# Rows shared by the last two expert blocks: matched and added on TensorE instead of through DRAM

**Profiler page.** How to read it: one execution, slowest core, us unless ns; L and a number is a source line. 1 busy time by engine, 2 the same in 40 slices (tenths; PEclk the granted TensorE clock), 3 DMA queues, 4 the chain that set the end, 5 groups by cost and what they waited for, 6 DMA issues and landing times.

```text
span 1727.5 us, 23123 instructions
## 1 busy us (share of the span) xinstructions
PE 1595.0 (92%) x8242; PEld 1303.0 (75%) x8242; DVE 1039.5 (60%) x1240; ACT 763.4 (44%) x800; POOL 568.3 (33%) x464
## 2 busy tenths in 40 slices
PE   7999999999999999995999994799999999999991
PEld 6888777777877788883788883678887877777771
DVE  5211355655655334435355556788888888888873
ACT  4210233332332422114221212577777777777762
POOL 2320353443553404320001102234434434544524
PEclk9999999999999999997999996799999999999995
DMA  6222333332230414327333352799999999999974
GB/s 219 98 98 79 116 110 99 101 91 65 87 97 32 134 51 145 128 80 285 110 122 121 121 192 89 291 357 369 369 368 365 371 367 369 375 367 369 378 273 171
DMA packets 111953, 346.73 MB, mean 201 GB/s; under 512 B 16059, under 2 KB 44907, under 8 KB 86160
## 3 DMA queue, kind: packets, MB, share of 16 engines
q1 hardware_dynamic: 101312, 327.08, 51.7%
q0 software_dynamic: 10576, 18.78, 4.2%
HBM read 301.90 MB, written 65.87 MB: 213 GB/s over the span
## 4 chain that ended last, share of the span: by engine, by line
PE 25%; DMA 14%; POOL 5%; DVE 4%; issue 4%; ACT 2%; SPq 1%; POOLq 0%; ACTq 0%; DVEq 0%
DMA x_nat<-h_mid,gather_at 6%; DMA we_raw<-in_w_experts 5%; PE banks_ffn L1777 2%; PE banks_ffn L1779 2%; PE banks_ffn L1778 2%; DVE we_lo L1937 2%; PE banks_ffn L1285 2%; PE banks_ffn L1287 2%; PE banks_ffn L1286 2%; POOL x_mid L2020 2%; PE banks_ffn L1272 2%; PE banks_ffn L1274 2%; PE banks_ffn L1273 2%; PE banks_ffn L1279 1%; PE banks_ffn L1795 1%
## 5 line engine op out<-in xcount | busy, mean ns | idle before, releaser
L1937 DVE TENSOR_TENSOR we_lo<-we_raw,we_hi 128x2048 fp32r<-128x2048 f32 x192 | 432.8, 2288 | 55.4 <-ACT we_hi L1841 52.3
L1841 ACT ACTIVATE we_hi<-we_raw 128x2048 fp32r<-128x2048 f32 x186 | 353.0, 1916 | 87.8 <-PE banks_ffn L1779 69.1
L956 PE MATMUL p_bank<-w_hi,ht_hi 128*128 128x512 f32 x720 | 305.2, 424 | 2.1 <-DVE ht_lo L723 1.6
L958 PE MATMUL p_bank<-w_hi,ht_lo 128*128 128x512 f32 x720 | 284.2, 395 | 0.0
L957 PE MATMUL p_bank<-w_lo,ht_hi 128*128 128x512 f32 x720 | 283.3, 393 | 0.0
L1777 PE MATMUL banks_ffn<-we_hi,x_hi 128*128 128x512 f32 x512 | 207.3, 405 | 2.9 <-DVE x_lo L1941 2.9
L924 POOL TENSOR_TENSOR beta<-beta,prod 128x512 f32<-128x512 f32 (+3 forms) x120 | 130.8, 1103 | 217.2 <-DVE prod L776 217.2
L1779 PE MATMUL banks_ffn<-we_hi,x_lo 128*128 128x512 f32 x512 | 201.5, 394 | 0.0
L1778 PE MATMUL banks_ffn<-we_lo,x_hi 128*128 128x512 f32 x512 | 200.8, 392 | 0.0
L776 DVE TENSOR_TENSOR_SCAN prod<-keep,prod 128x512 f32<-128x512 f32 (+3 forms) x120 | 128.2, 1097 | 84.7 <-ACT keep L631 78.6
L719 DVE COPY stage<-p_bank 128x512 f32<-128x512 f32 x90 | 61.9, 688 | 172.0 <-PE p_bank L958 171.7
(11 more groups left out here) (315 smaller groups left out, 2737.5 us busy)
## 6 DMA issues: line engine op xcount, KB each, us to landing
we_raw<-in_w_experts SPq DMA_DIRECT2D x192, 1024.0 KB, 11.0
projected<-stage SPq DMA_DIRECT2D x90, 256.0 KB, 2.0
w_raw<-in_w_main SPq DMA_DIRECT2D x80, 256.0 KB, 4.3
gates<-projected SPq DMA_DIRECT2D x9, 1024.0 KB, 5.0
qkvr<-projected SPq DMA_DIRECT2D x9, 768.0 KB, 5.3
o_nat<-mixed SPq DMA_DIRECT2D x9, 512.0 KB, 3.3
x_mid<-x_new SPq DMA_DIRECT2D x9, 512.0 KB, 2.9
h_mid<-h_new SPq DMA_DIRECT2D x9, 512.0 KB, 2.6
```

Source lines behind the costliest of these rows:

```text
L956: pe.matmul(out, ht_hi[:, k, rows], w_hi[:, j], start=(k == 0), stop=False)
L958: last = pe.matmul(out, ht_lo[:, k, rows], w_hi[:, j], start=False, stop=(k == KD - 1))
L1841: act.activation(w_hi[:, j], w_raw[:, j], ACT.Copy).then_inc(high[j], 1)
L1937: dve.tensor_tensor(w_lo[:, j], w_raw[:, j], w_hi[:, j].bitcast(F32), ALU.subtract).then_inc(split[j], 1)
```

**Old kernel.**

- Time, median of 3: 1732.13 us
- The profiled execution's own time: 1729.2 us
- Its span: 1727.5 us
- TensorE busy: 1595.0 us, 92%
- VectorE busy: 1039.5 us, 60%
- ScalarE busy: 763.4 us, 44%
- GpSimd busy: 568.3 us, 33%
- DMA, last two of 40 slices: 9 and 4 tenths
- Granted TensorE clock, 1700 to 1727.5 us: 0.50

**Reference program.**

```python
def rms_norm(x, gain):
    xf = xf * lax.rsqrt(jnp.mean(xf * xf, axis=-1, keepdims=True) + RMS_EPS)
...
    yb = lax.map(run_block, (xb, block_e)).reshape(P, h.shape[1])   # blocks of 128 slots, one expert each
    y_sorted = yb[dest] * expert_w.reshape(A)[order][:, None]
    return jax.ops.segment_sum(y_sorted, tok_sorted, num_segments=T)  # each frame: two slots
...
    x = x + hier_moe(h2, ...)
...
    y_prompt = rms_norm(yp, norm_final_gain)
    y_sample = rms_norm(ys, norm_final_gain)
```

**Modification.** Slots 0 are no longer written back. Both blocks' rows are gathered at once from x_mid. A 128 x 128 matrix `same` tells which slot of block `end - 2` has the frame of which slot of block `end - 1`: the frame numbers are spread over columns, transposed on TensorE and compared on VectorE. ScalarE moves the weighted rows of block `end - 2` out of PSUM, TensorE multiplies them by `same`, and VectorE adds the product to slots 1. Slots 0 whose frame is in both blocks get an address out of bounds for their final scatter. The sample's tile is loaded, normed and stored first. Mean and epsilon move from GpSimd to ScalarE (the square's scale, and a copy with a bias). The final scatters to the sample's output wait for the sample tile's store alone, those to the prompt's output for the prompt tiles' stores, and no scatter waits for another.

```diff
         gate_up(pe, end - 1, rows_next=None)
+        link.spread_rows(pe, banks[:, 7, 0:P])
         down(pe, end - 2)
         turn_hidden(pe, end - 1)
-        pe.wait_ge(link.slots_added, 1)
+        link.shared_rows(pe, y_out, turn_x)
         down(pe, end - 1, (G0, U0), 1, moved=False)
...
         open_gate(act, end - 1)
-        for t in range(4):
-            link.square_rows(act, t)
+        for o in range(2):
+            link.square_rows(act, o)
+        move_y(act, end - 2, done=link.prev_moved)
         hidden_high(act, end - 1)
-        for t in range(4, 6):
-            link.square_rows(act, t)
+        for o in range(2, 5):
+            link.square_rows(act, o)
         link.square_slots(act, 0)
-        for t in range(6, TILES):
-            link.square_rows(act, t)
+        for o in range(5, TILES):
+            link.square_rows(act, o)
         link.square_slots(act, 1)
...
         low_part(dve, U0, end)
-        for t in range(2):
-            link.norm_rows(dve, t)
+        link.match_slots(dve, banks[:, 7, 0:P])
+        link.norm_rows(dve, 0)
         hidden_low(dve, end - 1)
-        dve.wait_ge(d_used, end * 2)
-        link.add_slots(dve, 0, y)
-        for t in range(2, 6):
-            link.norm_rows(dve, t)
+        link.add_prev(dve)
+        for o in range(1, 5):
+            link.norm_rows(dve, o)
+        link.add_shared(dve, turn_x)
         link.norm_slots(dve, 0)
-        for t in range(6, TILES):
-            link.norm_rows(dve, t)
+        link.norm_rows(dve, 5)
         dve.wait_ge(d_used, end * 2 + 2)
-        link.add_slots(dve, 1, y)
+        link.add_last(dve, y)
+        link.norm_rows(dve, 6)
         link.norm_slots(dve, 1)
+        for o in range(7, TILES):
+            link.norm_rows(dve, o)
...
+    ORDER = (SAMPLE, *range(SAMPLE))
...
     def square_of(act, order, x, column, h=P):
-        if order:
-            act.wait_ge(squared, order)
-        act.activation(square[0:h], x, ACT.Square, accum_out=stat[0:h, 0, column:column + 1]).then_inc(squared, 1)
+        act.activation(square[0:h], x, ACT.Square, scale=D ** -0.5, accum_out=stat[0:h, 0, column:column + 1]).then_inc(
+            squared, 1)
+        act.wait_ge(squared, order + 1)
+        act.activation(stat[0:h, 1, column:column + 1], stat[0:h, 0, column:column + 1], ACT.Copy, bias=EPS).then_inc(meaned, 1)
...
+    def match_slots(dve, spread_t):
+        chain = lists.chain
+        dve.wait_ge(spread_turned, 1)
+        dve.tensor_scalar(same[:], spread_t, number[:, 0:1], None, ALU.is_equal).then_inc(matched, 1)
+        dve.wait_ge(matched, 1)
+        chain.link(dve.tensor_reduce(twice[:], same[:], X, ALU.max))
+        chain.mark(dve.tensor_copy(only[:, 1:2], number[:, 1:2]))
+        chain.link(dve.scalar_tensor_tensor(only[:, 0:1], twice[:], float(NOWHERE), number[:, 0:1], ALU.mult, ALU.add))
+        dve.tensor_copy(at_prompt[:], only[:]).then_inc(placed, 1)
...
+    def spread_rows(pe, spread_t):
+        pe.wait_ge(listed, 3)
+        pe.transpose(spread_t, spread[:], s.ident[:]).then_inc(spread_turned, 1)
+
+    def shared_rows(pe, y_prev, out):
+        pe.wait_ge(matched, 1)
+        pe.wait_ge(prev_moved, 1)
+        wide = out.rearrange("p k c -> p (k c)")
+        for n in range(D // N):
+            last = pe.matmul(wide[:, n * N:(n + 1) * N], same[:], y_prev[:, n * N:(n + 1) * N], start=True, stop=True)
+        last.then_inc(shared_done, 1)
+
+    def add_prev(dve):
+        dve.wait_ge(slots_in[0], 16)
+        dve.wait_ge(prev_moved, 1)
+        dve.tensor_tensor(x_slots[0], x_slots[0], link.y_out, ALU.add).then_inc(prev_added, 1)
+
+    def add_shared(dve, shared):
+        dve.wait_ge(slots_in[1], 16)
+        dve.wait_ge(shared_done, 1)
+        dve.tensor_tensor(x_slots[1], x_slots[1], shared.rearrange("p k c -> p (k c)"), ALU.add).then_inc(shared_added, 1)
+
+    def add_last(dve, y):
+        dve.wait_ge(shared_added, 1)
+        dve.scalar_tensor_tensor(x_slots[1], y[:], weight[:, 1:2], x_slots[1], ALU.mult, ALU.add).then_inc(last_added, 1)
...
     def root(pool, order, column, h=P):
-        pool.wait_ge(squared, order + 1)
-        pool.tensor_scalar(stat[0:h, 1, column:column + 1], stat[0:h, 0, column:column + 1], 1.0 / D, EPS, ALU.mult,
-                           ALU.add).then_inc(meaned, 1)
         pool.wait_ge(meaned, order + 1)
...
         gather_slots(0)
-        for t in range(4):
-            root_rows(pool, t)
-        pool.wait_ge(slots_added, 1)
-        for t in range(TILES):
-            pool.wait_ge(x_in[t], 16)
-        pool.indirect_dma_start(io["x_mid"], bass.IndirectOffsetOnAxis(ap=at[:, 0:1], axis=0), x_slots[0], None,
-                                bounds_check=last_frame, oob_is_err=False).then_inc(slots_back, 16)
-        for t in range(4, 6):
-            root_rows(pool, t)
-        pool.wait_ge(slots_back, 16)
         gather_slots(1)
+        for o in range(5):
+            root_rows(pool, o)
         root(pool, SQUARES["slots0"], TILES)
-        for t in range(6, TILES):
-            root_rows(pool, t)
+        for o in range(5, TILES):
+            root_rows(pool, o)
+        pool.wait_ge(placed, 2)
+        pool.wait_ge(sample_rows, 16)
+        pool.wait_ge(slots_normed, 1)
+        store_slots(0, io["y_sample"][0], at_sample, last_sample)
         root(pool, SQUARES["slots1"], TILES + 1)
-        pool.wait_ge(stored, 16 * TILES)
-        pool.wait_ge(slots_normed, 1)
-        store_slots(0, io["y_prompt"][0], at, last_prompt, prompt_stored)
-        store_slots(0, io["y_sample"][0], at_sample, last_sample, sample_stored)
         pool.wait_ge(slots_normed, 2)
-        pool.wait_ge(prompt_stored[0], 16)
-        store_slots(1, io["y_prompt"][0], at, last_prompt, prompt_stored)
-        pool.wait_ge(sample_stored[0], 16)
-        store_slots(1, io["y_sample"][0], at_sample, last_sample, sample_stored)
+        store_slots(1, io["y_sample"][0], at_sample, last_sample)
+        pool.wait_ge(prompt_rows, 16 * SAMPLE)
+        store_slots(0, io["y_prompt"][0], at_prompt, last_prompt)
+        store_slots(1, io["y_prompt"][0], at_prompt, last_prompt)
```

More of the change, by code:

```diff
@@ L1869, in hidden_high, with move_y @@
         act.activation(a_hi[:], turn_a[:], ACT.Copy).then_inc(a_high, 1)
-    def move_y(act, i, first=False):
+    def move_y(act, i, first=False, done=None):
         act.wait_ge(d_used, i * 2 + 4)
@@ L1874, in move_y @@
             act.wait_ge(y_scattered, i * 16)
-        act.activation(y_out, y[:], ACT.Copy, scale=share[:, bass.ds(i, 1)]).then_inc(y_moved, 1)
+        act.activation(y_out, y[:], ACT.Copy, scale=share[:, bass.ds(i, 1)]).then_inc(done or y_moved, 1)
     def block_act(act, i, before=True, y_before=True, first_y=False, more=True, first_down=False):
@@ L2046, in final @@
 def final(nc, s, io, sb, sem, link):
-    rows = [link.x_second] + [s.place(nc, f"x_final{t}", [P, D], F32, 8 * N + (t - 1) * D)[:] for t in range(1, TILES)]
+    ORDER = (SAMPLE, *range(SAMPLE))
+    rows = [link.x_second] + [s.place(nc, f"x_final{o}", [P, D], F32, 8 * N + (o - 1) * D)[:] for o in range(1, TILES)]
     x_slots, out_slots = [link.m_b[:], link.x_nat], [link.h_new[:], link.y_out]
@@ L2051, in final @@
     stat = sb("stat_final", [P, 3, TILES + 2])
-    at, at_sample, weight = sb("slot_at", [P, 2], I32), sb("slot_at_sample", [P, 2], I32), sb("slot_weight", [P, 2])
-    number, prompt = sb("slot_number", [P, 2]), sb("slot_prompt", [P, 2])
+    at, at_prompt, at_sample = sb("slot_at", [P, 2], I32), sb("slot_at_prompt", [P, 2], I32), sb("slot_at_sample", [P, 2], I32)
+    weight, number, only, shifted = (sb("slot_weight", [P, 2]), sb("slot_number", [P, 2]), sb("slot_only", [P, 2]),
+                                     sb("slot_shifted", [P, 2]))
@@ L2054, in final @@
+    spread, same, twice = sb("slot_spread", [P, P]), sb("slot_same", [P, P]), sb("slot_twice", [P, 1])
     gain_in = sem("gain_final_in")
[L2055 to L2058, removed]
-    slots_in = [sem(f"x_slots_in{w}") for w in range(2)]
@@ L2060, in final @@
[L2060 to L2066, removed]
+    x_in = [sem(f"x_final_in{o}") for o in range(TILES)]
@@ new lines, in final @@
+    squared, meaned, rooted, normed = (sem("squared_final"), sem("meaned_final"), sem("rooted_final"), sem("normed_final"))
+    prompt_rows, sample_rows = sem("prompt_rows_stored"), sem("sample_rows_stored")
+    listed, list_chain, spread_turned = sem("slots_listed"), sem("slot_list_chain"), sem("spread_turned")
+    matched, placed, prev_moved, shared_done = sem("matched"), sem("slots_placed"), sem("prev_moved"), sem("shared_done")
+    slots_in = [sem(f"x_slots_in{w}") for w in range(2)]
+    prev_added, shared_added, last_added, slots_normed = (sem("prev_added"), sem("shared_added"), sem("last_added"),
+                                                          sem("slots_normed"))
@@ L2068, in early_sync, with height @@
+    slots_stored = sem("slots_stored")
```

(83 more changed lines are left out.)

**Effect.** The kernel now needs 0.62% less time.

The changed kernel took 1720.24 us in the median of 5 runs (1719.03 to 1724.56), the kernel before 1732.11 us beside it (5 runs). The ratio is 0.9938, 95% interval 0.9923 to 0.9954: by it 10.7 us less (8.0 to 13.3); the two medians lie 11.9 us apart.

The account below looks back on a forecast made before the run. The prediction took ScalarE's eleven squares with epsilon as the tail's new limit, then power, norms, store and two prompt scatters. The last scatter beginning near 1709.5 to 1710.5 took 7 to 8 us off: 1725.0 us, range 1721.0 to 1730.0.

Parts of the forecast that it names:

- The write-back and second gather leave the chain: Before the last block's add: 5.23 us write-back and second gather go, TensorE sums duplicates; projection starts about 4 us earlier.
- The last block's add moves from 1707.7 to about 1695: On VectorE in the tail: the last block's add, at 1707.72 before, was to run at about 1695.
- ScalarE needs 1.7 us for each square with its epsilon step, and is done near 1699: New limit of the tail: eleven squares, some 1.7 us each with accumulator read and epsilon, done near 1699.
- The multiply-add behind each VectorE norm goes away: On GpSimd in the tail: the multiply-add that sat 1.28 us behind each VectorE norm was to vanish.
- Behind the last square one power and three norms, 3.8 us, to 1704.5: After ScalarE's last square: one power, the slots' norm, then norms 7 and 8, about 3.8 us, to 1704.5.
- Two prompt scatters follow without a wait: After tile 8's store lands near 1708: two prompt scatters, the last beginning near 1709.5 to 1710.5, before 1717.60.
- The other side, loads delayed by both gathers: At the nine final loads: both gathers delay them, last square at 1706 or so, end 1732 to 1733; no separate chance given.

**Why the prediction was right in direction and short in size.**

**The main cause.** Two parts of about equal size make most of the gain: four final scatters in a row became two behind the last store (4.9 us), and the write-back and second gather left the chain (4.2 us). The epsilon step's move adds 2.3 us. Eight kernels, with each of three parts there or not, gave the ratios to the kernel before in this table; the tail is the time from the first load of the final rows to the end of the span, in one profile of each.

| rows summed on TensorE | epsilon on ScalarE | free scatters | ratio (95%) | tail us |
|---|---|---|---|---|
| no | no | no | 1 | 52.0 |
| no | yes | no | 0.9985 (0.9972 to 0.9998) | 49.3 |
| no | no | yes | 0.9967 (0.9952 to 0.9981) | 47.2 |
| yes | no | no | 0.9989 (0.9980 to 0.9999) | 46.7 |
| no | yes | yes | 0.9969 (0.9957 to 0.9982) | 46.2 |
| yes | yes | no | 0.9955 (0.9942 to 0.9968) | 45.8 |
| yes | no | yes | 0.9943 (0.9927 to 0.9960) | 44.4 |
| yes | yes | yes | 0.9938 (0.9923 to 0.9954) | 41.4 |

Mean of the four ratios with a part less the mean of the four without, times 1732 us: the free order of the final scatters 4.9 us, the rows' route (summed on TensorE, no write-back) 4.2 us, the epsilon 2.3 us, each give or take 1.6 us (the intervals taken as independent, though kernels timed together share the runs of the kernel before). Together 11.3 us, beside 10.7 measured. By the tails the same means are 3.7, 4.1 and 1.9 us. Six of the kernels, all but the first two of the table, also load the sample's tile first, match the slots on VectorE and copy the weighted rows on ScalarE; what these do by themselves was not measured and is part of the means.

**Point by point.**

- *The write-back and second gather leave the chain.* Right. With them put back alone the kernel took 1724.69 us (the kernel before 1730.75 us beside it), half of the gain gone, GpSimd waiting 4.0 us for the loads and 4.1 us for the write-back. ScalarE's wait before its last square fell from 15.1 to 0.7 us. Two readings behind this step were too simple. Of the 15.1 us, 4.3 were not the gather's: its rows had landed at 1703.4 (1698.49 and 4.9 us), and the last add ran at 1707.72, behind norms that came as GpSimd's pairs let them. And TensorE's wait of 7.0 us, which the forecast put on the same chain, ended before the write-back was issued at 1692.98; it was for the first add to empty PSUM:

```profile
1688.13 0.79 PE L1795 MATMUL banks_ffn<-we_hi,a_hi 128*128 128x512 f32 x1 [7.05 <-DVE m_b L2114]
```

  The last projection began 12.7 us into the tail before, and 9.9 us after: 2.8 us earlier, where the forecast had 4.
- *The last block's add moves from 1707.7 to about 1695.* Right: it ran at 1696.62 in a profile whose tail began 2.3 us later. What it waited for was VectorE's queue, busy from 1691.9; the last down projection had ended at 1694.5. So TensorE's 3.2 us for the shared rows held up nothing there; their 1.2 us add on VectorE stood in that queue, and ScalarE waited 0.7 us for the last add.
- *ScalarE needs 1.7 us for each square with its epsilon step, and is done near 1699.* This is the step that was mis-sized. It takes 1.28 us, where a square alone took 1.24 (before, from start to start):

```profile
1687.22 1.06 ACT L2091 ACTIVATE m<-x_final 128x1024 f32<-128x1024 f32 x1
...
1688.46 1.06 ACT L2091 ACTIVATE m<-m_b 128x1024 f32<-128x1024 f32 x1
```

  The step itself is 0.20 us, but the next square starts 0.11 us after it began, so that it adds almost nothing to the pace. From the point where loads no longer hold ScalarE, six squares followed at that pace; six times 0.42 us are 2.5 us that the sum had put in the tail. ScalarE was done 21.5 us into the tail, where the forecast had 23.5.
- *The multiply-add behind each VectorE norm goes away.* Right in kind: with it put back the pair took 2.0 us again (1.28 and 0.55 us and gaps). The Trainium skill, "SBUF — State Buffer", section "Who interferes with whom", says that a VectorE instruction with two SBUF inputs contends with a GpSimd instruction that reads SBUF. The trace of the kernel before agrees: the same 128x1 multiply-add takes 0.18 us beside an idle VectorE and 1.28 us when it starts with a 1.28 us norm.

```profile
1699.66 0.18 POOL L2132 TENSOR_SCALAR stat_final<-stat_final 128x1 f32<-128x1 f32 x1
1700.53 1.28 DVE L2127 SCALAR_TENSOR_TENSOR h_new<-m_b,stat_final,gain_ffn 128x1024 f32<-128x1024 f32 x1 [2.23 <-POOL stat_final L2135]
1700.58 1.28 POOL L2132 TENSOR_SCALAR stat_final<-stat_final 128x1 f32<-128x1 f32 x1
```

  The forecast left out that the power then runs beside VectorE's instructions itself: in the changed kernel single powers take from 0.55 up to 1.16 us.
- *Behind the last square one power and three norms, 3.8 us, to 1704.5.* The sum does not come out as written: 1699 and 3.8 us make 1702.8, and 1704.5 is 1.7 us more. In the trace this stretch took 5.0 us and ended 26.5 us into the tail, where 1704.5 is 29.0. These 2.5 us are the 2.0 us of the squares and the slip of 1.7, less 1.2 us by which the stretch was longer than 3.8. Missed in it were two things: a sample scatter stood on GpSimd ahead of the last power (1698.15 to 1700.0) and held it 0.7 us, and two norms whose powers had been ready at 1697.9 stood behind the slots' norm. VectorE idled 1.55 us there. Putting these norms first wasn't tried.
- *Two prompt scatters follow without a wait.* Right: 1.26 us from the first start to the last, where four scatters took 6.33. With the old order put back alone the kernel took 1723.39 us (1730.75 us beside it), the tail 4.4 us longer.
- *The other side, loads delayed by both gathers.* The loads did take longer, 9.9 us from issue to landing in the median where it was 8.4, but ScalarE waited 1.1 us for them behind the first tile, before 2.2.

The forecast was 1725.0 us, 7 us less than before, in a range from 1721.0 to 1730.0; the median came out at 1720.24, just under the range, and the ratio times the 1732.13 us that the forecast started from is 1721.4. Direction and mechanism held; the size was 10.7 us. The last scatter was expected 34 to 35 us into the tail and began 31.5 us in. Some 5 of the 7 to 8 us forecast were the scatters, which gave 5.1; what lies ahead of the first prompt scatter was forecast at 2 to 3 us and gave 5.5, and the squares and the slip are most of that.

**What stays open.** With the rows' route alone the times show 1.9 us (0.2 to 3.5), the tail 5.3 us. One profile can't say whether its tail was short in that run alone. That its tail began 4.3 us later than before's is mostly no work of the change: 3.0 us were there 600 us ahead of the tail, in code that all eight kernels share. The intervals are wide for parts of this size too: the epsilon's share moves with its partners, from nothing beside the free scatters to 5.9 us beside the rows' route, so only its mean is to be trusted, and whether the parts hide each other in some pairings is not shown.

**What to carry to other kernels.**

Split a change into its parts and time every combination when runs of a kernel differ by some 5 us and each part is worth 2 to 5: the means over all pairings say more than any one pair. Look at the last few DMAs of a kernel: from first to last start four dependent scatters took 6.3 us and two free ones 1.3, and their order was worth as much (4.9 us) as the data dependence that the change was built around (4.2 us). When an engine's small step follows its own large one, take its price from the start-to-start distance in a trace, not from its duration.

**What the runs showed of the hardware that was not expected.**

Issuing an indirect DMA on GpSimd took about twice as long when VectorE was already running a norm. With the epsilon put back on GpSimd, the same kernel shows both cases (GpSimd's timeline):

```profile
1702.02 1.08 POOL L2195 DMA_INDIRECT out_y_sample<-h_new,slot_at_sample  x1 [0.25 <-issue]
...
1705.63 1.83 POOL L2195 DMA_INDIRECT out_y_sample<-y_out,slot_at_sample  x1 [1.61 <-DVE y_out L2171]
```

VectorE was idle from 1701.1 to 1704.06 and ran two norms from 1705.26 on. The changed kernel agrees: 1.85 us at 1698.15, with a norm from 1697.82 to 1699.1, and 0.96 us at 1708.07 with VectorE done. That is the time on GpSimd, not that of the transfer.

The two gathers of the changed kernel show the same beside a subtraction of two SBUF operands, and only for the gather that found it running: the one that began 0.13 us ahead of the subtraction took 1.06 us, the one that began during it 1.95 us.

```profile
1678.60 1.06 POOL L2189 DMA_INDIRECT m_b<-x_mid,slot_at  x1 [5.50 <-DMA x_mid<-y_out,scatter_at]
1678.73 2.28 DVE L1939 TENSOR_TENSOR we_lo<-we_raw,we_hi 128x2048 fp32r<-128x2048 f32 x1
1679.97 1.95 POOL L2189 DMA_INDIRECT x_nat<-x_mid,slot_at  x1 [0.31 <-issue]
```
